# A four-layer trunk on eight cores: pooling weights multiplied into branch C's input projection, with new places for its states' matmuls, the last projection's samples and some loads

## The diff under test

Per layer a new weight tile, `T_CXT`, holds the transposed `c_x` weights. During the first half's branch A (its third and fourth block) TensorE multiplies them by the pooling weights, four matmuls of 128 columns at each of eight places, and ScalarE copies the products to `cxw`. Both halves' branch C projects with `cxw`, so pooling works on rows that are already multiplied and the matmul on `pm` goes; the raw last 15 rows and the samples' rows of `c_x` are projected apart ahead of the second half's branch C, with the states' sums times the pooling weights. In the first half `T_CXT` takes the place of `T_CX` among the fills, one block earlier in branch A, between the third and the fourth weight tile. The preparation of the states (`CP`, `SpT`) moves from the merge stage to branch A of the first half. The last projection does its samples in 64 matmuls of 16 columns ahead of the last tile, whose own matmuls shrink from 272 to 256 columns; the sums of squares and the roots of the final norm move, and the final multiplications are shared differently between VectorE and GpSimd. The load of the first V tile waits for the first modulation tile instead of the fourth. The part of the diff that is left out is the plan's bookkeeping, the moved lines of the states' preparation, and buffers.

```diff
@@ -27,7 +27,7 @@
 POOL_WIN = (2, 4, 8, 16)
 
 
-RINGS = {"bank": 7, "side": 1, "tmp": 10, "pm": 8, "sq": 4, "small": 2}
+RINGS = {"bank": 7, "side": 1, "tmp": 10, "sq": 4, "small": 2}
 
 TILES = (((0, 512, 512), (512, 512, 512)), ((0, 384, 384), (384, 384, 384), (768, 256 + NS, 256)))
 
...
@@ -100,7 +101,17 @@
 
 def on_gpsimd(ti, kc):
 
-    return ti == 0 or (ti == 1 and kc < KC // 2)
+    return ti < 2 or kc >= KC - 3
+
+
+def stores(h, ti):
+
+    return ((0, 2), (2, 5), (5, 8)) if (h, ti) == (1, len(TILES[1]) - 1) else ((0, 4), (4, 8))
+
+
+def folds(h, m, ti):
+
+    return range(4 * m + 2 * ti - 8, 4 * m + 2 * ti - 6) if h == 0 and m >= 2 else ()
 
 
 def share(i, n, items):
...
@@ -508,7 +525,6 @@
             "bank": [self.es.enter_context(self.nc.psum_tensor("bk%d" % i, [128, 512], F32)) for i in range(RINGS["bank"])],
             "side": [self.es.enter_context(self.nc.psum_tensor("side", [128, 512], F32))],
             "tmp": [sb("tmp%d" % i, [128, W]) for i in range(RINGS["tmp"])],
-            "pm": [self.over("pm%d" % i, [128, W], BF16, "yB", 1024 * i) for i in range(RINGS["pm"])],
             "sq": [self.over("sq%d" % i, [128, W], BF16, "vb", 4096 + 1024 * i) for i in range(RINGS["sq"])],
             "small": [sb("small%d" % i, [128, 64]) for i in range(RINGS["small"])],
         }
...
@@ -587,6 +603,15 @@
                         for c, kind in enumerate(("p_ag", "p_ah", "p_ac", "p_ab")):
                             bk = bank(kind, l, h, m, ti)
                             project(bk[:, 0:n], lambda kc: w[:, (kc * 4 + c) * 128:(kc * 4 + c + 1) * 128], c0, n).then_inc(S[kind], 1)
+                        for i in folds(h, m, ti):
+                            if i == 0:
+                                e.wait_ge(*landed("m", l, h, T_CXT))
+                                e.wait_ge(S["pw_in"], 16 * (l + 1))
+                            wt = slot("m", l, h, T_CXT)
+                            bk = bank("p_f", l, i)
+                            for q in range(4):
+                                ins = e.matmul(bk[:, q * 128:(q + 1) * 128], wt[:, (4 * i + q) * 128:(4 * i + q + 1) * 128], self.pwb[:, i // 2, :], start=True, stop=True)
+                            ins.then_inc(S["p_f"], 1)
                     if m == 1 and "A" in places:
                         ada(*places["A"])
 
...
@@ -605,18 +630,22 @@
                     e.wait_ge(*at("v_full", l, 8))
                     for m in range(4):
                         ins = e.transpose(bk[:, m * NS:(m + 1) * NS], self.vS[:, m * 128:(m + 1) * 128], self.ident[:, :])
+                    for g in range(4):
+                        e.matmul(bk[:, (4 + g) * NS:(5 + g) * NS], self.pwb[:, g, :], self.SpB[:, g, :], start=True, stop=True)
+                    w = slot("m", l, h, T_CX)
+                    e.wait_ge(*landed("m", l, h, T_CX))
+                    for g in range(4):
+                        o = 8 * NS + g * (15 + NS)
+                        ins = project(bk[:, o:o + 15 + NS], lambda kc: w[:, (kc * 4 + g) * 128:(kc * 4 + g + 1) * 128], HALF - 15, 15 + NS)
                     ins.then_inc(S["p_vt"], 1)
 
 
-                if (l, h) == (0, 0):
-                    e.wait_ge(S["pw_in"], 16)
                 for g in range(5):
                     if g < 4:
-                        w = slot("m", l, h, T_CX)
-                        e.wait_ge(*landed("m", l, h, T_CX))
+                        e.wait_ge(*at("fold", l, 2 * g + 1))
                         for ti, (c0, n, n_p) in enumerate(tiles):
                             bk = bank("p_cx", l, h, g, ti)
-                            project(bk[:, 0:n], lambda kc: w[:, (kc * 4 + g) * 128:(kc * 4 + g + 1) * 128], c0, n).then_inc(S["p_cx"], 1)
+                            project(bk[:, 0:n], lambda kc: self.cxw[:, (g * 8 + kc) * 128:(g * 8 + kc + 1) * 128], c0, n).then_inc(S["p_cx"], 1)
                     if g:
                         w = slot("m", l, h, T_CG)
                         e.wait_ge(*landed("m", l, h, T_CG))
...
@@ -624,9 +653,6 @@
                             k = (l, h, g - 1, ti)
                             bk = bank("p_cg", *k)
                             project(bk[:, 0:n], lambda kc: w[:, ((g - 1) * 8 + kc) * 128:((g - 1) * 8 + kc + 1) * 128], c0, n).then_inc(S["p_cg"], 1)
-                            bk = bank("p_yc", *k)
-                            e.wait_ge(*at("pm", *k))
-                            e.matmul(bk[:, 0:n], self.pwb[:, l * 4 + g - 1, :], got("pm", "pm", *k)[:, 0:n], start=True, stop=True).then_inc(S["p_yc"], 1)
                 if "C" in places:
                     ada(*places["C"])
 
...
@@ -705,16 +731,26 @@
                             if q == 0:
                                 e.wait_ge(*at("mg", l, h, KC - 1, ti, 2))
                             for j in range(4 * q, 4 * q + 4):
-                                out_group(j, ti)
+                                out_group(j, ti, tiles[ti][1])
                     continue
                 for ti in range(len(tiles)):
                     e.wait_ge(*at("mg", l, h, KC - 1, ti, 2))
+                    if ti == len(tiles) - 1:
+                        bk = bank("p_ws")
+                        for j in range(KC):
+                            w = slot("m", l, h, T_WO + j // 4)
+                            for kc in range(KC):
+                                b = j % 4 * 8 + kc
+                                ins = e.matmul(bk[:, j * NS:(j + 1) * NS], w[:, b * 128:(b + 1) * 128], self.mg[:, kc, HALF:HW], start=kc == 0, stop=kc == KC - 1)
+                        ins.then_inc(S["p_ws"], 1)
                     for j in range(KC):
                         e.wait_ge(*landed("m", l, h, T_WO + j // 4))
-                        out_group(j, ti)
-                        if ti and j < 4:
-                            mean_square(nl, 1, ti - 1, (2 * j, 2 * j + 1), "bank")
-                mean_square(nl, 1, len(tiles) - 1, range(KC), "bank")
+                        out_group(j, ti, tiles[ti][2])
+                        if j == 5:
+                            mean_square(nl, 1, ti, range(4), "side")
+                        if ti and j < 2:
+                            mean_square(nl, 1, ti - 1, (2 * j + 4, 2 * j + 5), "side")
+                mean_square(nl, 1, len(tiles) - 1, range(4, KC), "side")
 
 
 
...
@@ -785,12 +823,15 @@
                         acc = tile("tmp", "a_cv", *k)
                         e.wait_ge(*at("a_z", *k))
                         e.activation(out=acc[:, 0:n_p], in_=self.zbuf[m % 2][:, 2 + c0:2 + c0 + n_p], func=AF.Identity, bias=cb, scale=w2).then_inc(S["a_cv"], 1)
+                        for i in folds(h, m, ti):
+                            e.wait_ge(*at("p_f", l, i))
+                            e.activation(out=self.cxw[:, i * 512:(i + 1) * 512], in_=got("bank", "p_f", l, i)[:, :], func=AF.Copy).then_inc(S["fold"], 1)
 
 
                 for g in range(5):
                     if g < 4:
                         if g >= 2:
-                            e.wait_ge(*at("cxo", l, h, g - 2))
+                            e.wait_ge(*(at("pm", l, h, g - 2, len(tiles) - 1) if h else at("cxo", l, g - 2)))
                         elif g == 0:
                             e.wait_ge(*at("zc", l, h, 3))
                         for ti, (c0, n, n_p) in enumerate(tiles):
...
@@ -803,9 +844,9 @@
                             si = tile("tmp", "c_si", *k)
                             e.wait_ge(*at("p_cg", *k))
                             e.activation(out=si[:, 0:n], in_=got("bank", "p_cg", *k)[:, 0:n], func=AF.Silu).then_inc(S["c_si"], 1)
-                            t = tile("tmp", "yc_b", *k)
-                            e.wait_ge(*at("p_yc", *k))
-                            e.activation(out=t[:, 0:n], in_=got("bank", "p_yc", *k)[:, 0:n], func=AF.Identity,
+                            t = got("tmp", "sc", *k)
+                            e.wait_ge(*at("pm", *k))
+                            e.activation(out=t[:, 0:n], in_=t[:, 0:n], func=AF.Identity,
                                          bias=self.pbs[:, l * 4 + g - 1:l * 4 + g], scale=self.col(O_PS + l * 4 + g - 1)).then_inc(S["yc_b"], 1)
 
 
...
@@ -1072,9 +1126,27 @@
                     e.wait_ge(*at("mix", l))
 
+
+                def pooled(g, ti, cx):
+
+                    k = (l, h, g, ti)
+                    c0, n, n_p = tiles[ti]
+                    w = POOL_WIN[g]
+                    s = got("tmp", "sc", *k)
+                    head = 16 if h == 0 and ti == 0 else 0
+                    if head:
+                        step(e.tensor_tensor(out=s[:, 0:16], in0=s[:, 0:16], in1=self.colsT[:, O_IC + g * 16:O_IC + (g + 1) * 16], op=ALU.mult), "d_pool")
+                        e.tensor_tensor(out=s[:, 0:16], in0=s[:, 0:16], in1=cx[:, 16:32], op=ALU.subtract)
+                    if n > n_p:
```

(112 more changed lines are left out.)

53 lines of the change are left out of this document (21 added, 32 removed).

## The computation

```python
def _layer(x, c, start, conv_prev, pool_prev, ...):
    shift, scale, gate = split(silu(c) @ w_ada + b_ada)
    h = rmsnorm(x, norm_g) * (1 + scale) + shift
    a_b, a_c, a_h, a_g, b_u, b_v, b_g, c_x, c_g, m_a, m_b, m_c = split(h @ w_in)
    conv_out, conv_new = short_conv(a_c * a_h, conv_prev, conv_w, conv_b)     # width 3
    y_a = a_b * conv_out * silu(a_g)
    v = layernorm(gelu(b_v), lnv_g, lnv_b)
    y_b = spatial_gate(gelu(b_u), v, sgu_w, sgu_b) * silu(b_g)                # chunks of 128
    # c_x in 4 groups of 128; group g: mean of the last 2, 4, 8 or 16 rows, minus the row
    pm, pool_new = multiscale_pool(c_x, pool_prev, start)   # pool_new: last 15 rows of c_x
    y_c = einsum('ntgi,gio->ntgo', pm, pool_w)
    y_c = (y_c + pool_b) * pool_scale * silu(c_g)
    merged = sigmoid(m_a) * (y_a @ w_branch[0]) + sigmoid(m_b) * (y_b @ w_branch[1]) \
           + sigmoid(m_c) * (y_c @ w_branch[2])
    return x + gate * (merged @ w_out), conv_new, pool_new, v_new
# four layers, D_MODEL 1024, branch width 512; a last rmsnorm with final_g
```

## Baseline

| | us |
|---|---|
| time, median of 3 runs | 2386.66 (lowest 2386.02) |
| the profiled execution, its own time | 2387.11 |
| its span (slowest core; all cores 2381.8 to 2385.5) | 2385.3 |
| TensorE busy | 2315.5 (97%) |
| VectorE busy | 1638.3 (69%) |
| ScalarE busy | 844.0 (35%) |
| GpSimd busy | 111.8 (5%) |
| HBM read over the span | 405.14 MB (12.00 MB written; 175 GB/s) |

### One profiled run, no edit

The page is one execution under the profiler, slowest core; times in us unless marked ns, Lnnn a source line. Parts: engine busy times, 40 slices in busy tenths (PEclk is TensorE's granted clock), DMA queues, the critical chain, the costliest instruction groups (busy, mean ns, idle before and its releaser), DMA issues.

```text
span 2385.3 us, 43749 instructions; the slowest of 8 cores (2381.8 to 2385.5 us)
## 1 busy us (share of the span) xinstructions
PE 2315.5 (97%) x14172; PEld 1291.4 (54%) x14172; DVE 1638.3 (69%) x3303; ACT 844.0 (35%) x1576; POOL 111.8 (5%) x203
## 2 busy tenths in 40 slices
PE   2999999999999999999999999999999999999996
PEld 1444446666644445666654444566664444466664
DVE  4675676866767667776677667776676756767776
ACT  3343233433324324343233333343333432334333
POOL 0000000000000000000000000000000000000001
PEclk6999999999999999999999999999999999999998
DMA  9964465754454355565444546455444433445452
GB/s 224 177 112 73 85 124 94 105 94 81 84 101 86 71 88 95 93 104 91 79 85 85 93 81 113 74 91 99 87 85 78 76 73 74 91 83 69 90 113 81
DMA packets 54412, 225.56 MB, mean 95 GB/s; under 512 B 14960, under 2 KB 22000, under 8 KB 30896
## 3 DMA queue, kind: packets, MB, share of 16 engines
q0 software_dynamic: 26928, 192.43, 47.4%
q1 hardware_dynamic: 27264, 30.35, 4.3%
HBM read 405.14 MB, written 12.00 MB: 175 GB/s over the span
## 4 chain that ended last, share of the span: by engine, by line
PE 94%; DMA 3%; DVE 2%; issue 1%; SPq 0%; ACT 0%; DVEq 0%; ACTq 0%; POOLq 0%
PE bk L530 64%; PE bk L680 14%; PE bk L698 9%; PE bk L580 5%; DMA sb_xT<-wa 2%; PE side L544 1%; PE bk L629 1%; PE bk L643 1%; DMA sb_slot<-wm 0%; DMA sb_slot<-wa 0%; DVE sb_nwb L877 0%; DVE sb_nwb L876 0%; DVE sb_rstd L878 0%; DVE sb_xT L927 0%; DVE sb_xT L1219 0%
## 5 line engine op out<-in xcount | busy, mean ns | idle before, releaser
L530 PE MATMUL bk<-sb_hT,sb_slot 128*128 128x512 bf16 (+2 forms) x8960 | 1658.6, 338 | 1.3 <-DVE sb_tmp L882 0.7
L530 PEld LDWEIGHTS bk<-sb_hT,sb_slot 128*128 128x128 bf16 x8960 | 872.8, 98 | 687.6 <-issue 5.9
L833 ACT ACTIVATE sb_tmp<-bk 128x512 f32<-128x512 f32 (+2 forms) x480 | 247.0, 515 | 695.3 <-PE bk L530 631.9
L1168 DVE SCALAR_TENSOR_TENSOR sb_tmp<-sb_tmp,bk 128x512 f32<-128x512 f32 (+2 forms) x480 | 277.4, 583 | 298.8 <-PE bk L680 257.0
L698 PE MATMUL bk<-sb_mg,sb_slot 128*128 128x512 bf16 (+2 forms) x1280 | 226.1, 338 | 1.1 <-DVE sb_msb L890 1.1
L698 PEld LDWEIGHTS bk<-sb_mg,sb_slot 128*128 128x128 bf16 x1280 | 125.1, 98 | 99.8 <-issue 1.3
L1261 POOL DMA_DIRECT2D sb_slot<-wm x160 | 85.7, 536 | 1933.3 <-PE bk L530 1402.7
L787 ACT ACTIVATE sb_tmp<-sb_zbuf,sb_colsT 128x512 f32<-128x512 f32 (+2 forms) x80 | 58.2, 728 | 227.6 <-DVE sb_zbuf L1027 227.6
L680 PE MATMUL bk<-sb_yA,sb_slot 128*128 128x384 bf16 (+2 forms) x640 | 137.8, 338 | 0.0
L680 PE MATMUL bk<-sb_yC,sb_slot 128*128 128x384 bf16 (+2 forms) x640 | 137.8, 338 | 0.0
L680 PE MATMUL bk<-sb_yB,sb_slot 128*128 128x384 bf16 (+2 forms) x640 | 137.8, 338 | 0.0
(11 more groups left out here) (124 smaller groups left out, 1652.5 us busy)
## 6 DMA issues: line engine op xcount, KB each, us to landing
sb_slot<-wm POOLq DMA_DIRECT2D x160, 1024.0 KB, 10.1
sb_slot<-wa POOLq DMA_DIRECT2D x22, 1024.0 KB, 9.4
sb_xT<-xp SPq DMA_DIRECT2D x2, 2048.0 KB, 13.1
sb_xT<-wa SPq DMA_DIRECT2D x2, 2048.0 KB, 31.4
yp<-sb_xT SPq DMA_DIRECT2D x4, 1024.0 KB, 10.0
sb_xT<-xp SPq DMA_DIRECT2D x2, 1536.0 KB, 29.4
yp<-sb_xT SPq DMA_DIRECT2D x4, 768.0 KB, 3.5
sb_lnv<-lnv SPq DMA_DIRECT2D x8, 256.0 KB, 13.2
```

The source lines that it names most:

```text
L530: ins = e.matmul(bk, weights(kc), self.hT[:, kc, c0:c0 + wd], start=kc == 0, stop=kc == KC - 1)
L833: e.activation(out=gt[:, 0:n], in_=got("bank", "p_gt", *k)[:, 0:n], func=AF.Tanh, scale=0.5).then_inc(S["gt"], 1)
L1168: e.scalar_tensor_tensor(out=gt[:, 0:n], in0=gt[:, 0:n], scalar=1.0, in1=got("bank", "p_br", *k)[:, 0:n], op0=ALU.add, op1=ALU.mult).then_ ...
```

## Expected

The prediction took TensorE to bound the kernel nearly everywhere. From 2386.7 us it took 1 for TensorE's work, 5 for the end and 2 for the start, giving 2378.7; it predicted 2378 us, range 2367 to 2388.

## Measured

Slower: a run takes 2.0% more time than it did.

The changed kernel took 2435.19 us (median of 4 runs, 2433.94 to 2435.67) beside 2386.66 us for the kernel before in the same comparison (median of 3, 2386.02 to 2388.14): ratio 1.0202, 95% interval 1.0186 to 1.0217, so 48 us slower.

The account below looks back on a forecast made before the run.

Parts of the forecast that it names:

- TensorE bounds the kernel, and its long streams show no waits: Nearly the whole kernel: TensorE is busy for 97% of the span, so a 512-column matmul in a stream costs 0.227 us.
- The work on TensorE falls by about 1 us: Branch C and the last projection: matmuls shed and added on TensorE net to about 1 us less.
- 14.6 - 7.3 - 4.3 - 1.9 + 0.4: TensorE, us: pooling matmuls shed 14.6; products add 7.3, states' projections 4.3; last projection's 16-column matmuls add 1.9, save 0.4.
- The end gets about 5 us shorter: VectorE's tail: last root 3.5 to 4 us earlier and finals 1.3 us shorter, about 5 us saved.
- The move of the middle root: VectorE's tail: middle tile's root, late among the last tile's additions, goes after the third addition; last root 3.5 to 4 us earlier.
- Five last finals on VectorE instead of eight are 1.3 us shorter: End of the kernel: eight finals ran 3.39 us on VectorE; with only five there, 1.3 us less.
- The early load of the first V tile saves 2 us: Start: TensorE waits 7.97 us for this tile; loading earlier, though sharing transfers with two modulation tiles, saves 2 us.
- The strongest way to slower: Branch A's fourth weight load, 5 us late in each of four layers: about 2399 us, within 2%; slower overall had 0.03.

## Afterwards

### Why the prediction was wrong, point by point

The main cause of the 48 us is a ring of ten temporary buffers, not the work on TensorE. The change keeps the pooled rows in the scan's ring buffer until branch C's last product, and drops the buffer for scaled rows, so that a group of a second half takes six buffers instead of nine. With that, ScalarE's second silu of a group needs a buffer that only VectorE's first product of the same group frees, and VectorE does this product behind three scans and poolings of the next group. ScalarE sat idle 58.6 us for it (24 times; never before the change). TensorE writes into seven banks that the other engines empty; at the mixing matmuls, the first of branch B's gating behind branch C, it found them full for 24.0 us (16 times), and in each of the four second halves its granted clock fell to half there. The stretch from mixing to merging in the four second halves grew from 128.7 to 167.4 us in sum: 25.8 us more of waits, 12.8 of work at the lower clock. With the silu tiles alone moved to four buffers of their own, and no order changed, the kernel took 2399.8 to 2401.4 us; the kernel before with nothing but the shared ring took 2419.3 instead of 2387.2. So the ring is shown from both sides, at 32 to 35 us. Most of the rest is at the end (about 6 us) and at the start (2 us).

- *TensorE bounds the kernel, and its long streams show no waits, so only its work was summed.* This is the step that failed. It holds for the trace of before and was carried to a kernel in which ScalarE's and VectorE's buffers are freed by other instructions. The prediction had no term for the ring at all, that is, it put it at nothing without a reason; it cost 32 to 35 us.
- *The work on TensorE falls by about 1 us.* Its parts sum to 1.5 (14.6 - 7.3 - 4.3 - 1.9 + 0.4), and they were right: products estimated at 7.3 us, 9.8 us of busy time for 128, but eight of them hold up the stream for 0.44 us, which makes 7.0; 30 ns for a 31-column projection, as estimated from the 17-column ones; 1.8 us for the samples' 64 matmuls against 1.9. First halves of layers 2 to 4 took 100.6, 100.6 and 99.0 us up to the mixing matmuls before and after, and with all three losses mended the four second halves took 3.8 us less up to there.
- *The clock.* The prediction priced no loss of clock. In the second half of the first layer, the stretch from mixing to merging lost 10.4 us. TensorE's waits at the mixing matmuls are 6.0 us of it (2.56 + 1.85 + 1.15 + 0.45), and its busy time grew from 32.5 to 36.5 us. The mean granted clock of that stretch was 0.88, which over 43.1 us is 10.3 us at 1.2 GHz instead of 2.4. Each wait was 2.6 us or less, with 4 to 6 small matmuls between; the clock fell all the same. The Trainium skill, "TensorE: Matmul & The Clock Gate", section "A second HAM failure mode: psum-queue depth-cycling", says that TensorE's small pauses between groups, when it cycles through banks, can throttle the array again. The trace agrees: the granted clock over three stretches of 3 us went 1.00, 0.83, 0.50.
- *The end gets about 5 us shorter.* It got 7.8 us longer (63.3 after 55.5 from the last projection's start). The move of the middle root was read rightly on VectorE, but the sums of squares at the sixth group of their own tile were not: TensorE takes them in order, and they need squares of additions that stand behind VectorE's root of the tile before. It waited 3.56 and 4.40 us there and ran its next matmuls at half the clock. With the sums placed behind the next tile's first groups, the stretch took 57.2 us and the kernel 2428.8 (one run). The last root then did start 4.2 us earlier than before, as estimated (3.5 to 4). But it took 2.4 us longer beside GpSimd, and 3.3 us more passed behind the last final, 2.2 of them in SyncE's wait for TensorE's queue at the end of the program, which the prediction did not have and no run explains.
- *Five last finals on VectorE instead of eight are 1.3 us shorter.* They took 3.65 us, for the most part beside GpSimd's three, against 3.39 for eight alone: 0.73 instead of 0.42 us each. The term had no price for two engines at once.
- *The early load of the first V tile saves 2 us.* It cost 2: the fourth modulation tile, which shares the transfers, came later (its cast on ScalarE began at 51.65 instead of 45.03 us), and V began at 58.85 instead of 57.39. With the old wait alone V began at 56.81 and the kernel took 2433.0. The prediction named the sharing but did not price it.
- *The strongest way to slower is a late fourth weight tile of branch A, with 2399 us.* TensorE has no wait for such a load in the changed kernel. The right rival was the ring, and the range ended 47 us below the time.

What is open: with the three losses mended together the kernel still took 2391.8 to 2393.6 us, 0.25% (0.14 to 0.36%) above before. The second halves gain 3.8 us up to the mixing matmuls and lose 7.8 from there to merging, 5.3 of them waits and 2.5 of them busy time, mostly where the clock falls once more (0.95 over the last layer's 36.0 us). ScalarE's silu still waits 8.4 us for VectorE's products (6 times) with its ring of four buffers. The length of that ring and VectorE's pace in branch C are both possible reasons; neither was tried. What the end gains from the earlier root and loses beside GpSimd was not tried apart either.

### What to carry to other kernels

When a change removes a buffer from a ring, or lets one live longer, count the ring places back for each kind of tile and halves or tile counts apart: if the place is freed by a later step of the same group, two engines fall into step, and an engine that was 97% busy starts to wait. Work taken off the bounding engine is no saving until that count is made. In an engine's in-order queue, put a reduction that needs another engine's latest results behind enough independent work, not behind the group that has just produced its input. When work moves to a second engine, price both engines at work at the same time, from a row where they are.

### What the runs showed of the hardware

In the first of the four places TensorE's clock fell to half with no wait longer than 2.56 us. After dense projections came 32 matmuls of 17 columns and 12 small mixing matmuls, a wait of 2.56 us and four more small matmuls; the granted clock was 1.00 up to there, and 0.50 from some 0.6 us into the next wait, of 1.85 us. It stayed there for some 10 us, the last 5.5 of them over dense projections.

VectorE beside GpSimd: the last finals, which read two tensors from SBUF, took 0.73 us each on average while GpSimd multiplied too for 2.85 of their 3.65 us, and 0.42 alone. In the kernel with the sums moved, the same step of the last root (L914) took 1.04 us beside GpSimd and 0.44 after it had ended:

```profile
2405.22 8.25 POOL L1331 TENSOR_TENSOR sb_xT<-sb_xT,sb_rstd 128x384 f32<-128x384 f32 x8 [4.93 <-DVE sb_rstd L914]
...
2412.73 1.04 DVE L914 SCALAR_TENSOR_TENSOR sb_rstd<-sb_nwb,sb_rstd 128x272 f32<-128x272 f32 x1
...
2414.97 0.44 DVE L914 SCALAR_TENSOR_TENSOR sb_rstd<-sb_nwb,sb_rstd 128x272 f32<-128x272 f32 x1
```

The Trainium skill, "SBUF — State Buffer", section "Who interferes with whom", says that a VectorE instruction with two SBUF inputs contends with a GpSimd instruction that reads SBUF, and that the order of issue decides which of the two is held up. The trace agrees that they contend (1.04 us beside 0.44); which of the two was held up at each step these rows don't show.
